# The pooled branch's output projection as 512-column products whose halves ScalarE and VectorE put together

## The chip, the cores and the metric

One NeuronCore of a Trainium2 chip runs the whole program. The metric is the time of one execution in device microseconds (us), as the median of several runs. Beside the plain runs there is one profiled execution, whose trace is read below; all times in the trace are in us from the start of its span, and on this kernel the profiled execution took 0.03% more than the median.

## The reference, cut to what matters

The program is two small transformer-like blocks in a row, each of two layers, over 256 tokens of width 1024, all in float32. The change touches the two attention layers of the first block. What they compute after the attention itself is this:

```python
pool_out = jnp.einsum('bsgc,gcd->bsgd', pooled, w_pool).reshape(B, S, POOL_WIDTH) * pool_scale
...
merged = jax.nn.sigmoid(g_pool) * (pool_out @ w_a) + jax.nn.sigmoid(g_attn) * (attn_out @ w_b)
return merged @ w_o
...
h = h + _token_mixer(_rmsnorm(h, norm1[layer]), ...)
h = h + _conv_ffn(_rmsnorm(h, norm2[layer]), w_up[layer], ...)
```

`pool_out @ w_a` (256 tokens x 1024 by 1024 x 1024) is the product that the change rewrites. `w_b`, `w_a`, `w_o` and then the feed-forward's `w_up` follow one another in the kernel, and each needs the one before it.

## The kernel before

**Products.** Every product is split in two so that float32 accuracy survives TensorE's faster fp32r form: a value is a high part (rounded to fp32r) and a low part (what is left), and a product is high x high + high x low + low x high. Weights arrive by DMA in blocks of 128 x 2048 (one entry of `PLAN` each, 1 MB, in the order of use) into four buffers `raw`. For each block ScalarE writes the high part (`split` at L1060, `w_hi`, three buffers), then VectorE the low part (`split` at L1467, `w_lo`, over the raw buffer). SyncE starts the load of block i when the product of block i-4 is done, ScalarE splits block i once that of block i-3 is done. So on both engines a `split_next(i)`, which makes the parts of block i+3, stands in a hand-written order between the steps that read out block i.

**Two forms of a block.** A block of 256 output columns over 8 chunks of 128 inputs has two output tiles of 128. The plain form (`gemm`, L573) runs, for each tile and chunk, three products of 256 columns (all 256 tokens): 2 x 8 x 3 = 48, into one PSUM bank. The form with halves (`gemm_halves`, L600 and L604) keeps the input's high and low part side by side, so that one product of 512 columns does the high weights with both, and one of 256 columns the low weights with the high input; chunks are taken in pairs, two products of 512 and then two of 256. That is 2 x 8 x 2 = 32 products into two banks, one for each tile, and each bank holds two halves of 256 columns that still have to be added. In q, k and the feed-forward's up blocks, which have this form, ScalarE copies the second halves from PSUM to SBUF and VectorE adds the first halves to them (`add_halves`, L1540). `wa`, `wo`, `g` and others have the plain form.

**Banks.** The planner in `make_plan` gives each block the bank among those allowed for its form that was read out longest ago; TensorE waits on `read_out` before it writes to it again. Banks 0 to 3 are the tensor `gemm`, 4 to 7 `aux`.

**The stage.** In each attention layer TensorE runs two blocks `wb`, four blocks `wa`, four blocks `wo` (numbers 0 to 3 here) and then the feed-forward's blocks, `up_a0` first. For block j of `wa`:

- VectorE (L1705 to L1712): `gated` reads the block from PSUM and multiplies it with the pooled branch's gate (L1595, `gate_p`); the sum with the attention branch goes to `tmp` (L1709); `lo` forms the low part of the pair of chunks 2j and 2j+1 (L1476, `pl`); then the split of `wa` j+3 (for j = 1 to 3 that is `wo` 0 to 2).
- ScalarE (L1192 to L1194): first the same block's split, then `hi` (L1073, `ph`), the high part of `tmp`, halfway between L1709 and L1476.

`wo` 0 begins when `wa` 3 is done. It takes its inputs in pairs of chunks as they become ready (`x_ready`): first chunks 0 to 5 of both tiles, which is 36 of the 48 products, and then chunks 6 and 7, the pair that comes from `wa` 3.

For each block of `wo`, VectorE adds it to the residual stream (`add_h`, L1534), ScalarE writes the scaled high part of the pair of chunks (L1085, two instructions), its squares (L1087) and the split of `wo` j+3, and VectorE the low part (L1490) and its own split (L1467). These are `up_a0`'s inputs, which it too takes in pairs, first chunks 0 to 5 of both tiles and then chunks 6 and 7.

Of the kernel before, what the change touches and what calls it, by code (L numbers as in the profile page):

```python
# [69 lines left out]
def ftiles(cols, kc, x0=0):  # L70
    return [(t * S, "f", [(c, x0 + c) for c in range(kc)], t * P, P, 0) for t in range(cols // P)]
# [11 lines left out]
def make_plan():  # L83
    plan = []

    def ffn(n):
        for j in range(PAIRS):
            plan.append(Block("up_a", n, 256, DC, htiles(256, DC), 2, halves=True))
            plan.append(Block("up_g", n, 256, DC, htiles(256, DC), 2, halves=True))
        for j in range(4):  # L90
            for k, (c0, kc) in enumerate(((0, 8), (8, 8), (16, 6))):
                plan.append(Block("down", n, 256, kc, htiles(256, kc, c0), 2, k == 0, k == 2, True))

    for layer in range(2):
        for kind in "vqkug":
            if kind == "v":
                for j in range(6):
                    plan.append(Block("v", layer, 512, 4, ttiles(512, 4, 4 * (j % 2)), 2, j % 2 == 0, j % 2 == 1))
                continue
            if kind in "qk":  # L100
                plan += [Block(kind, layer, 256, DC, htiles(256, DC), 2, halves=True) for _ in range(6)]
                continue
            plan += [Block(kind, layer, 256, DC, ftiles(256, DC), 1) for _ in range({"u": 4, "g": 6}[kind])]
        pool = [((2 * g + t) * S, "f", [(2 * g + c, 2 * g + c) for c in range(2)], t * P, P, 0)
                for g in range(4) for t in range(2)]
        plan.append(Block("pool", layer, 256, DC, pool, 0))
        plan += [Block("g", layer, 256, DC, ftiles(256, DC), 1) for _ in range(2)]
        plan += [Block("wb", layer, 512, 4, ftiles(512, 4), 2) for _ in range(2)]
        plan += [Block("wa", layer, 256, DC, ftiles(256, DC), 1) for _ in range(4)]
        plan += [Block("wo", layer, 256, DC, ftiles(256, DC), 1) for _ in range(4)]  # L110
        ffn(layer)
    for kind in ("eu", "eu", "ef", "ef", "eq", "eq", "ei", "ei", "eg", "eg", "glu"):
        if kind == "glu":
            plan.append(Block("glu", 0, 512, 4, ftiles(512, 4, 4), 2))
        else:
            plan.append(Block(kind, 0, 256, DC, ttiles(256, DC) if kind == "ei" else ftiles(256, DC), 1))
    plan += [Block("eo", 0, 512, 4, ftiles(512, 4, 4 if j < 2 else 0), 2, j < 2, j >= 2, fixed=2 * (j % 2))
             for j in range(4)]
    ffn(2)
    plan += [Block("mp", 0, 256, DC, ftiles(256, DC), 1) for _ in range(3)]  # L120
    uq = [Block("uq", 0, 384, 3, ftiles(384, 3, 3), 2) for _ in range(4)]
    uk = [Block("uk", 0, 512, 2, ftiles(512, 2), 2) for _ in range(2)]
    uv = [Block("uv", 0, 512, 2, ttiles(512, 2), 2) for _ in range(2)]
    plan += [uk[0], uv[0], uq[0], uq[1], uk[1], uq[2], uv[1], uq[3]]
    plan += [Block("mo", 0, 256, DC, ftiles(256, DC), 1) for _ in range(4)]
    ffn(3)

    out, last, bank = 0, [0] * 8, 0  # L130
    for b in plan:
        b.freed = 0
        if b.start and b.banks:
            free = (0, 2, 6) if b.halves else {1: (0, 1, 2), 2: (0, 2), 4: (0,)}[b.banks]
            bank = min(free, key=lambda k: max(last[k:k + b.banks])) if b.fixed is None else b.fixed
            b.freed = max(last[bank:bank + b.banks])
        bank = bank if b.fixed is None else b.fixed
        b.bank = bank
        if b.stop and b.banks:
            out += 1  # L140
            b.out = out
            for k in range(bank, bank + b.banks):
                last[k] = out
    return plan
# [68 lines left out]
def two_blocks_kernel(nc, a):  # L213
    ctx = ExitStack()
    with ctx:
# [42 lines left out]
        ub = tile("ub", r_hid + 36 * K, [P, DC, S + 2 * PADT])  # L258
        ph = tile("ph", r_hid, [P, DC, S], F32R)
        pl = tile("pl", r_hid + 8 * K, [P, DC, S], F32R)  # L260
        po_h = tile("po_h", r_hid + 16 * K, [P, DC, S], F32R)
        po_l = tile("po_l", r_hid + 36 * K, [P, DC, S], F32R)
        gate_p = tile("gate_p", r_gate, [P, DC, S])
        gate_a = tile("gate_a", r_gate + 8 * K, [P, DC, S])
        lg = tile("lg", r_att, [P, S + 2 * NC])
# [261 lines left out]
        def _(pe):  # L527
# [174 lines left out]
            def mixer(layer):  # L702
# [37 lines left out]
                for j in range(2):  # L740
                    gemm(first("wb", layer) + j, ao_h, ao_l)
                for j in range(4):
                    gemm(first("wa", layer) + j, po_h, po_l, {0: (x_ready, 1), 4: (x_ready, 1)} if j == 0 else ())
                for j in range(4):
                    gemm(first("wo", layer) + j, ph, pl, BY_PAIR if j == 0 else ())
                ffn(layer, {j: lambda j=j: s5_part(j) for j in range(9)} if layer else {})
# [303 lines left out]
        def _(act):  # L1050
# [104 lines left out]
            def mixer(layer):  # L1155
# [41 lines left out]
                    gate(layer, 6 + j)  # L1197
                split_all(first("wb", layer), 2)
                for j in range(4):
                    split_next(first("wa", layer) + j)  # L1200
                    hi(ph[:, 2 * j:2 * j + 2, :], tmp[:, 2 * j:2 * j + 2, :], 0.5)
                feed_after(first("wo", layer), named(f"norm2.{layer}"))

            me.take(ones_ready)
# [253 lines left out]
        def _(v):  # L1458
# [156 lines left out]
            def mixer(layer):  # L1615
# [88 lines left out]
                ia = first("wa", layer)  # L1704
                for j in range(4):  # L1705
                    g = gate_p[:, 2 * j:2 * j + 2, :].rearrange("p c s -> p (c s)")
                    gated(g, g, psum(ia + j), read_out)
                    me.settle()
                    me.give(v.tensor_tensor(tmp[:, 2 * j:2 * j + 2, :], gate_a[:, 2 * j:2 * j + 2, :],  # L1709
                                            gate_p[:, 2 * j:2 * j + 2, :], ALU.add), x_f32)  # L1710
# [817 lines left out]
```

How the kernel before makes its waits and increments, by code:

```python
    def take(self, sem, events=1):  # L205
        self.taken[sem.name] = self.taken.get(sem.name, 0) + events
        self.eng.wait_ge(sem, self.taken[sem.name])
# [1 line left out]
    def settle(self):  # L209
        self.eng.wait_ge(*self.last)
# [225 lines left out]
        @block.sync  # L436
# [21 lines left out]
            def weights(i):  # L458
                b = PLAN[i]
                if i >= RAW:
                    sp.wait_ge(mm_done, i - RAW + 1)
                load(raw[i % RAW][:, 0:b.used],
                     a["weights"][OFFSETS[i] * P:OFFSETS[i + 1] * P].rearrange("(p n) -> p n", p=P), raw_in[i % RAW])
# [10 lines left out]
            def store_table(k):  # L474
                sp.wait_ge(tab_copied, k + 1)
                if k:
                    load(ctab_dram.rearrange("h p n -> p h n"), ctab[:, :, :], tab_out[k])
                else:
                    load(tab_dram.rearrange("h p n -> p h n"), tab.rearrange("p h r n -> p h (r n)"), tab_out[k])
# [1 line left out]
            def load_bias(c):  # L481
                if c == 0:
                    for s_ in tab_out:
                        sp.wait_ge(s_, 16)
                    sp.wait_ge(s5_kept, 1)
                rows, q, n = slice(NC * (c % 2), NC * (c % 2) + NC), c // 2, 2 * NC
                for k in range(CLASS):
# [15 lines left out]
                    load(s5_bc[:, :, :, :], a["s5_b"], s5b_in)  # L504
                if i == first("v", 1) + 1:
                    sp.wait_ge(v_made, 1)
                    load(v_dram, s5_made.rearrange("p r g c q n -> p (r g c q n)"), v_out)
# [476 lines left out]
            def head_read(hd):  # L984
                pe.wait_ge(pv_read, heads_before + hd + 1)
```

## Time and profile before

| | |
|---|---|
| median of 3 runs | 1483.77 us (1483.75 to 1484.26) |
| the profiled execution | 1484.17 us |
| its span in the trace | 1482.4 us |
| TensorE busy | 1470.4 us, 99% of the span |
| VectorE, ScalarE, GpSimd busy | 76%, 53%, 33% |
| granted TensorE clock | 0.998 of 2.4 GHz |

In the views below PE is TensorE, DVE VectorE, ACT ScalarE, POOL GpSimd. A matmul's recorded duration includes its way through the array and overlaps its neighbours, so what a product costs TensorE is read from the distance between starts, not from the duration. In the timeline a row stands for one instruction or several of a kind (the count is behind the x), with its start and length in us, and in brackets how long its engine had been idle before it and on whom it had waited.

### The profile page before, as it was taken

To read this page: it belongs to the slowest core of one execution; us is meant where nothing else is said; L and a number is where in the kernel's file an instruction comes from. 1 tells how busy PE (TensorE), PEld (TensorE's weight loads), DVE (VectorE), ACT (ScalarE), POOL (GpSimd) and SP (SyncE) were. 2 spreads that over 40 slices of the span, in tenths; PEclk is the share of its full clock that TensorE was granted. 3 is DMA by queue.
4 is the path that set the end of the run, shared out by engine and by line. 5 is a ranking of instruction groups with operands and counts; after the bars stand their busy time and mean duration, and the time that the engine had idled before them with its cause. 6 is when DMAs were issued, how large, how long until landed. Compare 5 with 4: busy or idle time off the path is not lost.

```text
span 1482.4 us, 24158 instructions
## 1 busy us (share of the span) xinstructions
PE 1470.4 (99%) x10278; PEld 1328.7 (90%) x10278; DVE 1125.5 (76%) x1172; ACT 791.3 (53%) x915; POOL 486.0 (33%) x295
## 2 busy tenths in 40 slices
PE   9999999999999999999999999999999999999997
PEld 7889999888888889999888889998888899988886
DVE  7867666798787867666889676978987558788853
ACT  6544544666544344544766547356665446765632
POOL 2306200254698508000255744002454000135410
PEclk9999999999999999999999999999999999999999
DMA  7675354555556574366555454335555534355552
GB/s 271 233 221 184 128 178 178 181 189 199 180 189 252 189 256 143 143 235 238 189 189 182 160 180 172 117 118 191 178 196 184 185 132 160 143 184 185 192 185 78
DMA packets 48587, 269.97 MB, mean 182 GB/s; under 512 B 11488, under 2 KB 14816, under 8 KB 19552
## 3 DMA queue, kind: packets, MB, share of 16 engines
q1 hardware_dynamic: 48480, 268.43, 51.5%
q8 instruction: 81, 1.33, 0.4%
q14 instruction: 26, 0.21, 0.0%
HBM read 261.59 MB, written 6.82 MB: 181 GB/s over the span
## 4 chain that ended last, share of the span: by engine, by line
PE 95%; DVE 2%; ACT 1%; DMA 0%; issue 0%; SPq 0%; DVEq 0%; ACTq 0%
PE gemm L573 29%; PE gemm L600 26%; PE gemm L604 13%; PE aux L600 13%; PE aux L604 6%; PE aux L573 1%; PE aux L626 1%; DVE x_two L1490 1%; PE gemm L685 1%; DVE w_lo L1467 1%; ACT w_hi L1060 1%; PE aux L805 0%; PE gemm L1001 0%; PE gemm L687 0%; PE aux L662 0%; PE aux L675 0%
## 5 line engine op out<-in xcount | busy, mean ns | idle before, releaser
L1467 DVE TENSOR_TENSOR w_lo<-raw,w_hi 128x2048 fp32r<-128x2048 f32 (+2 forms) x246 | 579.5, 2359 | 145.9 <-ACT w_hi L1060 144.5
L1060 ACT ACTIVATE w_hi<-raw 128x2048 fp32r<-128x2048 f32 (+2 forms) x246 | 457.2, 1859 | 217.2 <-PE gemm L573 110.6
L600 PE MATMUL gemm<-x_two,w_hi 128*128 128x512 f32 x928 | 291.9, 396 | 0.5 <-DVE w_lo L1467 0.5
L573 PE MATMUL gemm<-x_two,w_hi 128*128 128x256 f32 x1184 | 216.8, 285 | 0.0
L604 PEld LDWEIGHTS gemm<-x_two,w_lo 128*128 128x128 f32 x928 | 174.3, 188 | 41.2
L2179 POOL TENSOR_TENSOR tmp<-tmp 128x512 f32<-128x512 f32 x24 | 38.0, 1584 | 468.1 <-ACT tmp L1087 455.3
L573 PEld LDWEIGHTS gemm<-x_two,w_hi 128*128 128x128 f32 x1184 | 184.4, 192 | 0.4
L604 PE MATMUL gemm<-x_two,w_lo 128*128 128x256 f32 x928 | 182.3, 278 | 0.0
L2301 POOL TENSOR_TENSOR cv<-cv,rstd 128x512 f32<-128x512 f32 x44 | 115.5, 2624 | 180.5 <-ACT cv L1140 180.5
L573 PE MATMUL gemm<-x_two,w_lo 128*128 128x256 f32 x592 | 167.4, 283 | 0.0
L600 PE MATMUL gemm<-y_two,w_hi 128*128 128x512 f32 x528 | 166.3, 396 | 0.0
L600 PE MATMUL aux<-x_two,w_hi 128*128 128x512 f32 x512 | 161.0, 396 | 0.0
L2304 POOL TENSOR_TENSOR y_two<-cv,y_two 128x512 fp32r<-128x512 f32 x44 | 108.5, 2465 | 103.2 <-ACT y_two L1120 103.2
L600 PEld LDWEIGHTS gemm<-x_two,w_hi 128*128 128x128 f32 x928 | 141.4, 189 | 1.0 <-DVE w_lo L1467 0.9
L604 PEld LDWEIGHTS gemm<-y_two,w_lo 128*128 128x128 f32 x528 | 99.2, 188 | 23.5
L604 PEld LDWEIGHTS aux<-x_two,w_lo 128*128 128x128 f32 x512 | 96.2, 188 | 22.7
L573 PEld LDWEIGHTS gemm<-x_two,w_lo 128*128 128x128 f32 x592 | 113.4, 192 | 0.0
L1562 DVE SCALAR_TENSOR_TENSOR cv<-ar,par,cv 128x255 f32<-128x255 f32 (+1 forms) x176 | 108.2, 655 | 6.2 <-ACT cv L1134 4.7
L604 PE MATMUL gemm<-y_two,w_lo 128*128 128x256 f32 x528 | 103.7, 278 | 0.0
L604 PE MATMUL aux<-x_two,w_lo 128*128 128x256 f32 x512 | 100.6, 278 | 0.0
L600 PEld LDWEIGHTS gemm<-y_two,w_hi 128*128 128x128 f32 x528 | 80.3, 189 | 0.0
L1116 ACT ACTIVATE low<-gemm 128x512 f32<-128x512 f32 x56 | 33.4, 596 | 86.4 <-PE gemm L604 86.3
(384 smaller groups left out, 2713.0 us busy)
## 6 DMA issues: line engine op xcount, KB each, us to landing
raw<-in_weights SPq DMA_DIRECT2D x222, 1024.0 KB, 4.8
raw<-in_weights SPq DMA_DIRECT2D x16, 768.0 KB, 4.3
raw<-in_weights SPq DMA_DIRECT2D x8, 512.0 KB, 4.5
raw<-in_weights SPq DMA_DIRECT2D x4, 576.0 KB, 3.6
s_inputs<-s_made SPq DMA_DIRECT2D x1, 2048.0 KB, 9.3
s_outputs<-s_cw SPq DMA_DIRECT2D x1, 2048.0 KB, 11.2
s_v<-s_inputs SPq DMA_DIRECT2D x1, 2048.0 KB, 9.3
s_cw<-s_outputs SPq DMA_DIRECT2D x1, 2048.0 KB, 10.5
```

What stands on the lines that cost most here:

```text
L573: mm = pe.matmul(out, lhs, rhs, start=fresh and m == 0, stop=end and m == 2, skip_group_check=True)
L600: pe.matmul(dst[:, off:off + BANK], wh[:, wc, c0:c0 + P], both[:, xc, :, :], start=b.start and wc == 0, stop=b.stop and k + 2 == len(pairs ...
L604: mm = pe.matmul(dst[:, off:off + S], wl[:, wc, c0:c0 + P], both[:, xc, 0, :], start=False, stop=b.stop and k + 2 == len(pairs), skip_grou ...
L626: mm = pe.matmul(A[:, o:o + S], ones[:, :], by_class(src[:, c, :]) if classes else src[:, c, :], start=c == 0, stop=c == count - 1, skip_g ...
L685: pe.matmul(G[:, o:o + P], va[:, t, n], pt[:, t, :], start=t == 0, stop=False, skip_group_check=True)
L1060: me.give(act.activation(w_hi[i % SPL][:, 0:n], raw[i % RAW][:, 0:n], ACT.Copy), w_hi_ready)
L1116: me.give(act.activation(low[:, k % 2, :, :], halves_of(psum(i + k))[1], ACT.Copy), low_ready)
L1467: me.give(v.tensor_tensor(w_lo[i % RAW][:, 0:n], raw[i % RAW][:, 0:n], w_hi[i % SPL][:, 0:n].bitcast(F32), ALU.subtract), w_lo_ready)
L1562: ins = v.scalar_tensor_tensor(out=c[:, t, o0:o1], in0=x[:, t, o0 + sh:o1 + sh], scalar=vec(f"conv{k}.{n}", 2 * j + t), in1=c[:, t, o0:o1] ...
L2179: me.give(g.tensor_tensor(out, x, y, op), s)
L2301: me.give(g.tensor_tensor(c, c, scale, ALU.mult), act_scaled)
L2304: me.give(g.tensor_tensor(yl[:, 2 * j:2 * j + 2, :], c, yh[:, 2 * j:2 * j + 2, :].bitcast(F32), ALU.subtract), y_ready)
```

## The change

The four `wa` blocks of each attention layer take the form with halves: `htiles` instead of `ftiles`, two banks instead of one, `gemm_halves` instead of `gemm`. The pooled branch's input `po` becomes one tile that spans the old places of `po_h` and `po_l`, so that both parts can be one operand; high and low part of a chunk are two runs of 256 values that lie 20 KB apart. ScalarE gets, for each block, one copy of the second halves into the block's part of `tmp`, ahead of the split and of `hi`; for the last block the split comes after `hi` instead of before it. VectorE gets one `add_halves` for each block, in place in `tmp`, and `gated` then reads `tmp` instead of PSUM. The planner allows these blocks banks 0 and 2 only; blocks after them move between banks 0 to 3.

```diff
-        plan += [Block("wa", layer, 256, DC, ftiles(256, DC), 1) for _ in range(4)]
+        plan += [Block("wa", layer, 256, DC, htiles(256, DC), 2, halves=True) for _ in range(4)]
...
-            free = (0, 2, 6) if b.halves else {1: (0, 1, 2), 2: (0, 2), 4: (0,)}[b.banks]
+            free = ((0, 2) if b.kind == "wa" else (0, 2, 6)) if b.halves else {1: (0, 1, 2), 2: (0, 2), 4: (0,)}[b.banks]
...
-        po_h = tile("po_h", r_hid + 16 * K, [P, DC, S], F32R)
-        po_l = tile("po_l", r_hid + 36 * K, [P, DC, S], F32R)
+        po = tile("po", r_hid + 16 * K, [P, 2, 20 * K // 4], F32R)
+        po_two = po[:, :, 0:DC * S].rearrange("p q (c s) -> p c q s", c=DC)
+        po_h, po_l = po_two[:, :, 0, :], po_two[:, :, 1, :]
...
-                    gemm(first("wa", layer) + j, po_h, po_l, {0: (x_ready, 1), 4: (x_ready, 1)} if j == 0 else ())
+                    gemm_halves(first("wa", layer) + j, po_two, {0: (x_ready, 1), 4: (x_ready, 1)} if j == 0 else ())
...
                 for j in range(4):
-                    split_next(first("wa", layer) + j)
+                    me.give(act.activation(tmp[:, 2 * j:2 * j + 2, :], halves_of(psum(first("wa", layer) + j))[1], ACT.Copy),
+                            low_ready)
+                    if j < 3:
+                        split_next(first("wa", layer) + j)
                     hi(ph[:, 2 * j:2 * j + 2, :], tmp[:, 2 * j:2 * j + 2, :], 0.5)
+                split_next(first("wa", layer) + 3)
...
-                    gated(g, g, psum(ia + j), read_out)
+                    x = tmp[:, 2 * j:2 * j + 2, :]
+                    add_halves(x, ia + j, x)
+                    me.settle()
+                    gated(g, g, x.rearrange("p c s -> p (c s)"))
```

On ScalarE, around the last two `wa` blocks of the first layer, the kernel before has these instructions (`w_hi` rows are splits, `ph` is `hi`, the last rows are the work on `wo` 0):

```order
L1060 ACTIVATE w_hi_55<-raw_51 128x2048 [waits mm_done,raw_in2]
L1073 ACTIVATE ph<-tmp 128x512 [waits x_f32]
L1060 ACTIVATE w_hi_53<-raw_52 128x2048 [waits mm_done,raw_in3]
L1073 ACTIVATE ph<-tmp 128x512 [waits x_f32]
L1085 ACTIVATE x_two<-h,par 128x256 [waits read_out]
```

At the same place the changed kernel has these:

```order
L1201 ACTIVATE tmp<-gemm 128x512 [waits mm_done]
L1061 ACTIVATE w_hi_55<-raw_51 128x2048 [waits mm_done,raw_in2]
L1074 ACTIVATE ph<-tmp 128x512 [waits x_f32]
L1201 ACTIVATE tmp<-gemm 128x512 [waits mm_done]
L1074 ACTIVATE ph<-tmp 128x512 [waits x_f32]
L1061 ACTIVATE w_hi_53<-raw_52 128x2048 [waits mm_done,raw_in3]
L1086 ACTIVATE x_two<-h,par 128x256 [waits read_out]
```

A copy has come ahead of each block's other work, and the last split (into `w_hi_53`, the weights of `wo` 2) has moved behind the last `ph`.

On VectorE the same place, from the last `wa` block to the first of `wo`, reads in the kernel before:

```order
L1595 SCALAR_TENSOR_TENSOR gate_p<-gate_p,gemm 128x512
L1709 TENSOR_TENSOR tmp<-gate_a,gate_p 128x512
L1476 SCALAR_TENSOR_TENSOR pl<-tmp,ph 128x512
L1467 TENSOR_TENSOR w_lo_59<-raw_52,w_hi_53 128x2048
L1534 TENSOR_TENSOR h<-h,gemm 128x512
```

and in the changed one:

```order
L1545 TENSOR_TENSOR tmp<-tmp,gemm 128x512
L1600 SCALAR_TENSOR_TENSOR gate_p<-gate_p,tmp 128x512
L1717 TENSOR_TENSOR tmp<-gate_a,gate_p 128x512
L1481 SCALAR_TENSOR_TENSOR pl<-tmp,ph 128x512
L1472 TENSOR_TENSOR w_lo_59<-raw_52,w_hi_53 128x2048
L1539 TENSOR_TENSOR h<-h,gemm 128x512
```

One instruction has come in at the head; the order of the others is as it was.

## Rows read from the trace of the kernel before

**Rows 1.** The page, busy time by engine, DMA issues, and the chain that ended last.

```profile
PE 1470.4 (99%) x10278; PEld 1328.7 (90%) x10278; DVE 1125.5 (76%) x1172; ACT 791.3 (53%) x915; POOL 486.0 (33%) x295
...
PE 95%; DVE 2%; ACT 1%; DMA 0%; issue 0%; SPq 0%; DVEq 0%; ACTq 0%
...
raw<-in_weights SPq DMA_DIRECT2D x222, 1024.0 KB, 4.8
```

**Rows 2.** Windows: stretch, its length, busy us (x count) by engine, PEclk.

```profile
218.80:241.84 23.04, 23.04 (x194) 23.04 (x193) 16.34 (x14) 9.23 (x7) 0.00 (x0) 1.00 0.52 183
...
277.00:282.57 5.57, 5.57 (x34) 4.86 (x33) 3.77 (x7) 4.40 (x5) 0.00 (x0) 1.00 0.54 188
655.34:678.38 23.04, 23.04 (x195) 23.04 (x194) 16.34 (x14) 9.22 (x7) 0.00 (x0) 1.00 0.53 183
```

**Rows 3.** Timeline of all engines, first layer, where a q block follows another.

```profile
81.50 0.63 PE L600 MATMUL aux<-x_two,w_hi 128*128 128x512 f32 x2
...
81.75 0.60 ACT L1164 ACTIVATE low<-gemm 128x512 f32<-128x512 f32 x1 [3.16 <-PE gemm L604]
...
82.25 1.91 ACT L1060 ACTIVATE w_hi<-raw 128x2048 fp32r<-128x2048 f32 x1
82.46 0.69 DVE L1540 TENSOR_TENSOR low<-low,gemm 128x512 f32<-128x512 f32 x1 [1.54 <-ACT low L1164]
```

**Rows 4.** Timeline of DVE, first layer, from the last wa block on.

```profile
242.04 0.69 DVE L1595 SCALAR_TENSOR_TENSOR gate_p<-gate_p,gemm 128x512 f32<-128x512 f32 x1 [0.34 <-PE gemm L573]
242.77 0.69 DVE L1709 TENSOR_TENSOR tmp<-gate_a,gate_p 128x512 f32<-128x512 f32 x1
244.57 0.69 DVE L1476 SCALAR_TENSOR_TENSOR pl<-tmp,ph 128x512 fp32r<-128x512 f32 x1 [1.11 <-ACT ph L1073]
245.18 2.28 DVE L1467 TENSOR_TENSOR w_lo<-raw,w_hi 128x2048 fp32r<-128x2048 f32 x1
247.81 0.69 DVE L1534 TENSOR_TENSOR h<-h,gemm 128x512 f32<-128x512 f32 x1 [0.34 <-PE gemm L573]
...
251.79 2.29 DVE L1467 TENSOR_TENSOR w_lo<-raw,w_hi 128x2048 fp32r<-128x2048 f32 x1 [1.36 <-ACT w_hi L1060]
254.00 0.68 DVE L1534 TENSOR_TENSOR h<-h,gemm 128x512 f32<-128x512 f32 x1
...
266.40 0.68 DVE L1534 TENSOR_TENSOR h<-h,gemm 128x512 f32<-128x512 f32 x1
268.13 0.88 DVE L1490 SCALAR_TENSOR_TENSOR x_two<-h,par,x_two 128x256 fp32r<-128x256 f32 x2 [1.05 <-ACT x_two L1085]
```

**Rows 5.** Timeline of ACT, the same stretch.

```profile
242.10 1.92 ACT L1060 ACTIVATE w_hi<-raw 128x2048 fp32r<-128x2048 f32 x1 [3.32 <-PE gemm L573]
243.93 0.61 ACT L1073 ACTIVATE ph<-tmp 128x512 fp32r<-128x512 f32 x1
...
249.34 0.61 ACT L1087 ACTIVATE tmp<-h 128x512 f32<-128x512 f32 x1
249.86 1.90 ACT L1060 ACTIVATE w_hi<-raw 128x2048 fp32r<-128x2048 f32 x1
```

**Rows 6.** Timeline of PE: wo 0 begins; up_a0's sixth group of four products, and its seventh.

```profile
241.84 0.28 PE L573 MATMUL gemm<-ph,w_hi 128*128 128x256 f32 x1
...
268.37 0.63 PE L600 MATMUL aux<-x_two,w_hi 128*128 128x512 f32 x2
...
269.06 0.73 PE L600 MATMUL aux<-x_two,w_hi 128*128 128x512 f32 x2
```

**Rows 7.** Timeline of DVE and of PE in the second layer, at the same places.

```profile
684.34 0.69 DVE L1534 TENSOR_TENSOR h<-h,gemm 128x512 f32<-128x512 f32 x1 [0.34 <-PE gemm L573]
...
705.60 0.73 PE L600 MATMUL aux<-x_two,w_hi 128*128 128x512 f32 x2
```

**Rows 8.** One line's instructions in two stretches, ns min/median/max: scattered and plain operand.

```profile
L626 PE MATMUL aux<-tmp,ones x4: 617/630/633, 22.4 to 23.7; 128*128 128x256 f32 x4
...
L626 PE MATMUL aux<-tmp,ones x4: 379/379/381, 270.6 to 271.2; 128*128 128x256 f32 x4
```

## The prediction, on record before the changed kernel ran

> **What bounds the kernel now.** I read the page first. TensorE is busy for 99% of the span and makes up 95% of the chain that ended last [rows 1]. So a gain has to come out of TensorE's own time, and a loss from a place where it begins to wait. Next come the windows [rows 2]. The four `wa` blocks of the first layer take 23.04 us, 5.76 each, which is 48 products 0.12 us apart; the second layer's take the same. A block in the form with halves takes 5.57 us (8 groups of four products in the feed-forward). TensorE's clock is granted in full in all of these stretches, at the 2.4 GHz level.
>
> Then the timelines of VectorE and ScalarE, since `wa` ends in a hand-over: its results have to come back as the input of `wo`. The reader is to see two things there. In the `wa` stage VectorE still waits for TensorE: 0.34 us before the add of `wo` 0, at 247.81 [rows 4]. From that add on it is the other way round: the adds of `wo` 0, 1 and 3 start at 247.81, 254.00 and 266.40, which is 6.19 or 6.20 us a block against TensorE's 5.76, because add, ScalarE's work, ScalarE's split and VectorE's split follow one another (VectorE waits 1.36 us for ScalarE's split at 251.79). The last low part is ready at 268.13 + 0.88 = 269.01. TensorE comes to the seventh group of `up_a0`, which needs it, at 269.06, and that group's row is 0.73 us long where the sixth's is 0.63 [rows 6]: **the hand-over is already just late, by 0.1 us**. Whatever delays the add of `wo` 0 reaches TensorE in full; whatever TensorE saves before it is waited away again. The second layer has the same rows 436.53 or 436.54 us later [rows 7].
>
> **The change, part by part.** All times are of the first layer, on the clock of the trace before.
>
> TensorE. Four blocks of 5.57 us instead of 5.76 save 0.76 us: `wa` 3 ends at 218.80 + 22.28 = 241.08 instead of 241.84 [rows 2, 6]. This takes the price of the feed-forward's halves for `wa`'s. The one difference is the operand in two runs of 1 KB that lie apart, which no row of before has. Its nearest rows are on one side the feed-forward's operand in one run (no cost), on the other a product that reads every fourth value, whose recorded duration is 630 ns against 379 [rows 8], 0.25 us more. I take no cost, since one jump in 512 values is far nearer to none than to a jump at every value. The Trainium skill's page SBUF — State Buffer, section Door 1: The DMA port swizzle, says that each access that crosses to a new 16-byte line pays; by it two long runs cross no more lines than one, and the sum stays.
>
> The saving itself can be put against a rule. The row gives 0.19 us a block. The Trainium skill's page TensorE: Matmul & The Clock Gate, section Back-to-back issue gap, puts an isolated product at N/2.4 + 2.5 ns; by that 48 products of 256 columns would take 5.24 us, and 16 of 512 with 16 of 256 would take 5.20, an estimate that leaves 0.04 us a block. The rows have 5.76 and 5.57, so I go by the rows.
>
> ScalarE and VectorE. The q blocks show the new pattern: next block's first product at 81.50, copy at +0.25, ScalarE's split 0.50 behind the copy, VectorE's add 0.71 behind it [rows 3]. So `wa`'s add comes 0.96 us after the block's end; before, `gated` came after 0.20 us. From there: `gated` 0.73 later and the sum another 0.73 later (the distance 242.04 to 242.77), the sum lasts 0.69, a hand-over 0.03 (243.93 + 0.61 to 244.57), `hi` 0.61, hand-over 0.03, the split 0.61 behind the start of `lo`, and the next instruction 2.21 behind the start of the split (251.79 to 254.00) [rows 4, 5]. ScalarE's split, 1.91 us, is over by 0.75 + 1.91 = 2.66, before the sum is at 3.11, so here it delays nothing. The weights' DMA has a block's time and takes 4.8 us [rows 1]. VectorE's round is 0.73 + 0.73 + 0.69 + 0.03 + 0.61 + 0.03 + 0.61 + 2.21 = 5.64 us, more than the new block's 5.57: it falls behind by 0.07 a block, 0.21 by the fourth.
>
> `wa` 3 therefore: add at 241.08 + 0.96 + 0.21 = 242.25, `gated` 242.98, sum 243.71 to 244.40, `hi` 244.43 to 245.04, `lo` 245.07 to 245.76. `wo` 0 needs it after 36 products, at 241.08 + 36 x 0.12 = 245.40: **a first wait of some 0.4 us**, new. It costs nothing by itself, because something later is worse.
>
> The moved split. Before, the split for `wo` 2 began at 242.10, ahead of `hi`, and was done when VectorE came to it at 245.18. Now it stands behind the last `hi`: start 244.43 + 0.52 (as 249.34 to 249.86), length 1.90, end 246.85 [rows 5]. What is queued behind VectorE's wait for it is VectorE's split at 246.88, and behind that the add of `wo` 0, at 246.88 + 2.21 = 249.09. TensorE would have allowed it at 241.08 + 5.76 + 0.4 + 0.21 = 247.45. Before, it was at 247.81: **1.28 us later**.
>
> From there on it is the old chain, engine for engine, and all of it shifts: low part ready at 270.29, TensorE at the seventh group by 241.08 + 5.76 + 0.4, three more blocks (17.28) and six groups (4.18), at 268.70: a wait of 1.6 us. The gain is in this already. The feed-forward after it, its squares and its splits hang on the same chain and shift with it. The banks cost nothing: `wa` 2 and 3 wait for adds that end some 4 us before they begin. Sum: 2 layers x 1.28 = **2.56 us slower**. The profiled execution would go from 1484.17 to 1486.7; it stood 0.40 above the median, which goes from 1483.77 to **1486.3**.
>
> **The rivals.**
>
> *The hand-over is hidden.* If the lateness did not reach `up_a0`, the gain would show whole: 2 x 0.76 = 1.52 us, 1482.3. For it speaks that VectorE is busy for only 16.34 of the 23.04 us of `wa`'s stage [rows 2]; the 0.1 us at 269.06 and the 6.19 us round speak against it. Chance 0.14, with all mixtures down to half of the forecast's loss.
>
> *The products give nothing back and the chain is paid in full.* If `wa`'s blocks stay at 5.76 us, VectorE's 5.64 fits, and the add of `wo` 0 comes 0.96 + 0.73 + 0.73 + 0.69 + 0.03 + 0.52 + 1.90 + 0.03 + 2.21 = 7.80 us after `wa` 3 instead of 247.81 - 241.84 = 5.97: 1.83 a layer, 3.7 in all, 1487.4. This decides once the two runs cost 0.012 us for each of 16 products. Against it stands the row of 5.57; for it, that no row has two runs. Chance 0.10. The Trainium skill's formula above lands near this one: with 0.04 us a block it makes 2 x (1.83 - 0.16) = 3.3 us.
>
> *The two runs are read like scattered values.* At 0.25 us for each of 16 x 8 products, 32 us, about 1516. Chance 0.02: the row for it jumps at each value.
>
> **How the numbers follow.** The forecast has 0.74. Ten hand-overs of a few hundredths of a us each leave it 0.4 us a layer either way, 1485.5 to 1487.1. The range that leaves out no more than 2 in 10 takes in the second rival and some mixtures: 1484.6 to 1487.8. A measurement of this kernel tells about 0.2% from no change, 3.0 us: slower begins at 1486.74 and faster at 1480.80. Faster is hardly there (0.02, below the first rival's time); slower takes the second and third rival and the upper part of the forecast's own range, 0.12 + 0.14 = 0.26; the rest, 0.72, is within.
>
> **What would show it.** Right: `wa` blocks 5.57 us apart; a gap in TensorE of some 0.4 us after 36 products of `wo` 0 and of some 1.6 us before the seventh group of `up_a0`, in both layers; VectorE's split before the add of `wo` 0 waiting for ScalarE by more than 0.5 us; that add some 8.0 us after `wa` 3, against 5.97. Wrong: an add of `wo` 0 that waits for TensorE, an `up_a0` without a wait, blocks at 5.76, or a feed-forward whose start is late but whose end is not.

## The result, and the profile after

| | before | after |
|---|---|---|
| median of the runs made side by side, us | 1483.88 (1483.03 to 1484.77) | 1486.32 (1485.47 to 1487.30) |
| ratio after / before | | 1.0017, 95% interval 1.0011 to 1.0023 |
| profiled execution, us | 1484.17 | 1486.19 |
| its span, us | 1482.4 | 1484.4 |
| mean granted TensorE clock | 0.998 | 0.999 |

Three single executions were disturbed (3726.63 us of the changed kernel, 1588.03 of the kernel before, 1795.53 of the kernel before with three early splits, below); they stand in no range and no ratio, and no median moves by more than 0.03 us without them. The change costs 2.44 us by the medians, 0.17%: a real difference by the interval, yet within the 0.2% that the prediction counted as no change. 1486.3 us had been forecast.

The page of the changed kernel: busy time by engine, and the shares of the chain that ended last.

```profile
PE 1469.6 (99%) x10150; PEld 1322.0 (89%) x10150; DVE 1130.7 (76%) x1180; ACT 795.8 (54%) x923; POOL 486.3 (33%) x295
...
PE 89%; DVE 6%; ACT 3%; issue 1%; DMA 0%; SPq 0%; DVEq 0%; ACTq 0%
```

Beside [rows 1]: 128 products are gone, 64 in each layer, and TensorE is busy 0.8 us less. VectorE and ScalarE have 8 more instructions each. The chain shows where it went: TensorE's share falls from 95 to 89%, VectorE's rises from 2 to 6 and ScalarE's from 1 to 3. The end now hangs on hand-overs for longer. Such a share counts which engine was last, not what was lost; the waits say what was lost.

The waits of TensorE in the changed kernel (line, who is waited for, total us, times, longest):

```profile
PE aux L601 <- DVE x_two L1495: 2.7, 2, 1.4
...
PE gemm L574 <- DVE pl L1481: 0.4, 2, 0.2
```

Two waits on `x_two` in `up_a0`, two on `pl` in `wo` 0. They lie in TensorE's timeline (start, us, line and operation, and in brackets the idle time before it and who ended it), first layer but for the last row:

```profile
240.55 0.28 PE L574 MATMUL gemm<-ph,w_hi 128*128 128x256 f32 x1
...
244.75 0.28 PE L574 MATMUL gemm<-ph,w_lo 128*128 128x256 f32 x1
245.24 0.39 PE L574 MATMUL gemm<-ph,w_hi 128*128 128x256 f32 x1 [0.21 <-DVE pl L1481]
...
268.01 0.40 PE L605 MATMUL aux<-x_two,w_lo 128*128 128x256 f32 x2
269.76 0.74 PE L601 MATMUL aux<-x_two,w_hi 128*128 128x512 f32 x2 [1.35 <-DVE x_two L1495]
...
271.28 1.03 PE L627 MATMUL aux<-tmp,ones 128*128 128x256 f32 x4
...
707.58 0.73 PE L601 MATMUL aux<-x_two,w_hi 128*128 128x512 f32 x2 [1.34 <-DVE x_two L1495]
```

The bracket is shorter than the delay, since a product's recorded length reaches past the start of the next one. Counted by starts: the product at 245.24 was due 0.12 us after 244.75, at 244.87, and is 0.37 late. The seventh group of `up_a0` was due at 268.01 + 0.23 = 268.24 (a pair of that kind takes 0.23) and is 1.52 late. The second layer's is 437.82 us behind the first's, where before it was 436.54 [rows 6, 7]: 1.28 us more.

The stage of the four `wa` blocks and the stretch behind the wait, as windows (stretch, length, busy us and count of PE, PEld, DVE, ACT, POOL, then the granted clock, DMA share, GB/s):

```profile
218.26:240.55 22.29, 22.29 (x131) 19.45 (x129) 17.03 (x17) 11.04 (x10) 0.00 (x0) 1.00 0.53 189
270.00:276.00 6.00, 6.00 (x34) 5.21 (x34) 4.80 (x3) 5.20 (x5) 0.85 (x1) 1.00 0.48 178
```

The four blocks take 22.29 us, 5.57 each, against 23.04 [rows 2], and behind the wait of 1.35 us the clock is granted at 1.00, the 2.4 GHz level. This execution comes to `wa` 0 at 218.26, 0.54 us earlier than the one before (218.80), ahead of the first changed instruction. Times of the two executions are compared from there: the seventh group, 0.70 later in the trace (269.76 against 269.06), is 1.24 later counted from `wa` 0, 51.50 us behind it instead of 50.26. Behind that group nothing is made up. From the product at 271.28, the first behind `up_a0`, to the second layer's `wa` 0 it is 384.81 us (384.78 before), and from the same product of the second layer to TensorE's last product 763.42 (763.43 before).

VectorE, the last `wa` block and the hand-over:

```profile
241.67 0.68 DVE L1545 TENSOR_TENSOR tmp<-tmp,gemm 128x512 f32<-128x512 f32 x1
...
243.11 0.69 DVE L1717 TENSOR_TENSOR tmp<-gate_a,gate_p 128x512 f32<-128x512 f32 x1
244.50 0.69 DVE L1481 SCALAR_TENSOR_TENSOR pl<-tmp,ph 128x512 fp32r<-128x512 f32 x1 [0.70 <-ACT ph L1074]
246.30 2.29 DVE L1472 TENSOR_TENSOR w_lo<-raw,w_hi 128x2048 fp32r<-128x2048 f32 x1 [1.11 <-ACT w_hi L1061]
248.51 0.68 DVE L1539 TENSOR_TENSOR h<-h,gemm 128x512 f32<-128x512 f32 x1
...
268.82 0.88 DVE L1495 SCALAR_TENSOR_TENSOR x_two<-h,par,x_two 128x256 fp32r<-128x256 f32 x2 [1.04 <-ACT x_two L1086]
```

and ScalarE beside it:

```profile
240.75 0.60 ACT L1201 ACTIVATE tmp<-gemm 128x512 f32<-128x512 f32 x1 [1.93 <-PE gemm L605]
243.83 0.63 ACT L1074 ACTIVATE ph<-tmp 128x512 fp32r<-128x512 f32 x1 [2.48 <-DVE tmp L1717]
244.37 1.90 ACT L1061 ACTIVATE w_hi<-raw 128x2048 fp32r<-128x2048 f32 x1
```

Three things are to be seen against [rows 4, 5]. VectorE's split (246.30) now waits 1.11 us for ScalarE's, where before it followed on `pl` without a gap. The add of `wo` 0 (248.51) no longer waits for TensorE: it comes 248.51 - 240.55 = 7.96 us after the end of `wa` 3, against 5.97. And ScalarE stands idle for 2.48 us ahead of the last `ph`: the 1.90 us split that comes behind it would have fitted into that gap.

### The profile page after: what moved, and what is told of

It reads as the page before. It is cut to its first block, busy times and chain, and to the rows that moved or that the text cites. A ratio compares the mean times of both kernels' runs of the same rounds, so it can differ in the third digit from the quotient of the medians.

```text
span 1484.4 us, 23926 instructions
## 1 busy us (share of the span) xinstructions
PE 1469.6 (99%) x10150; PEld 1322.0 (89%) x10150; DVE 1130.7 (76%) x1180; ACT 795.8 (54%) x923; POOL 486.3 (33%) x295
## 4 chain that ended last, share of the span: by engine, by line
PE 89%; DVE 6%; ACT 3%; issue 1%; DMA 0%; SPq 0%; DVEq 0%; ACTq 0%
PE gemm L601 27%; PE gemm L574 23%; PE gemm L605 13%; PE aux L601 12%; PE aux L605 6%; DVE w_lo L1472 3%; ACT w_hi L1061 2%; PE aux L574 1%; PE aux L627 1%; PE gemm L686 1%; DVE x_two L1495 1%; PE aux L806 0%; PE gemm L1002 0%; ACT x_two L1086 0%; PE gemm L688 0%
## 5 line engine op out<-in xcount | busy, mean ns | idle before, releaser
L2312 POOL TENSOR_TENSOR y_two<-cv,y_two 128x512 fp32r<-128x512 f32 x44 | 105.4, 2395 | 101.8 <-ACT y_two L1121 101.8
L601 PEld LDWEIGHTS aux<-x_two,w_hi 128*128 128x128 f32 x512 | 78.0, 189 | 3.2 <-DVE x_two L1495 3.1
```

Source lines behind the costliest of these rows:

```text
L601: pe.matmul(dst[:, off:off + BANK], wh[:, wc, c0:c0 + P], both[:, xc, :, :], start=b.start and wc == 0, stop=b.stop and k + 2 == len(pairs ...
L2312: me.give(g.tensor_tensor(yl[:, 2 * j:2 * j + 2, :], c, yh[:, 2 * j:2 * j + 2, :].bitcast(F32), ALU.subtract), y_ready)
```

## The experiments

Kernels made from the changed one are compared with it (1486.32), the others with the kernel before; every ratio is against the kernel before, run beside them, whose median was 1483.74 to 1483.79 there and 1483.88 beside the changed kernel. So a difference of two medians carries a few tenths of a us of scatter. A part of it arises before the stage: the profiled executions come to `wa` 0 at 217.89 to 220.00 us. The time from `wa` 0 to the seventh group of `up_a0` in the profiled execution leaves that part out, and is given beside the medians; it is called the run-up (50.26 us in both layers before, 51.50 and 51.49 in the changed kernel's two layers).

### The moved split, put back

```diff
-                    if j < 3:
-                        split_next(first("wa", layer) + j)
+                    split_next(first("wa", layer) + j)
                     hi(...)
-                split_next(first("wa", layer) + 3)
```

> The changed kernel with ScalarE's last split (the weights of wo 2) put back ahead of the last hi, the rest as changed. My theory: the moved split is what delays VectorE's add of wo 0. With it back, VectorE splits right behind lo and the add starts 2.82 us after lo instead of 4.01 (the changed kernel's trace: lo at 244.50, the add at 248.51), 1.19 us earlier in each layer, and TensorE's wait before the seventh group of up_a0 shrinks from some 1.7 us to some 0.5. Time 2.4 us below the changed kernel, about 1483.9, the kernel before within 0.3. Rival: the loss comes from the copy and the added add, that is from results that come 0.76 us later and from VectorE's longer round: then the time stays near 1486.3.

Measured: 1483.62 us (1483.14 to 1484.54), ratio 1.0001 (0.9992 to 1.0009). ScalarE, VectorE and TensorE of that kernel, first layer:

```profile
241.14 1.91 ACT L1061 ACTIVATE w_hi<-raw 128x2048 fp32r<-128x2048 f32 x1
243.73 0.63 ACT L1074 ACTIVATE ph<-tmp 128x512 fp32r<-128x512 f32 x1 [0.69 <-DVE tmp L1715]
```

```profile
244.39 0.69 DVE L1479 SCALAR_TENSOR_TENSOR pl<-tmp,ph 128x512 fp32r<-128x512 f32 x1 [0.70 <-ACT ph L1074]
245.00 2.28 DVE L1470 TENSOR_TENSOR w_lo<-raw,w_hi 128x2048 fp32r<-128x2048 f32 x1
247.21 0.68 DVE L1537 TENSOR_TENSOR h<-h,gemm 128x512 f32<-128x512 f32 x1
```

```profile
267.91 0.40 PE L605 MATMUL aux<-x_two,w_lo 128*128 128x256 f32 x2
268.45 0.73 PE L601 MATMUL aux<-x_two,w_hi 128*128 128x512 f32 x2
```

The split is over before `ph` can start, `ph` comes no later for it, and VectorE's split follows on `pl` at once. The seventh group was due at 268.14 and is 0.31 late instead of 1.52. So the place of one instruction in ScalarE's queue in each layer is worth 2.70 us by the medians, 2.59 when each is set against the kernel before beside it, and 2.40 by the run-up (50.30 and 50.29). That is about as much as the whole loss.

### The moved split alone, in the kernel before

```diff
-                    split_next(first("wa", layer) + j)
+                    if j < 3:
+                        split_next(first("wa", layer) + j)
                     hi(...)
+                split_next(first("wa", layer) + 3)
```

> The kernel before with only the last split moved behind the last hi, no halves. My theory: without a split ahead of it, hi starts at 243.49 instead of 243.93, the split runs from 244.01 to 245.91 and VectorE's from 245.94, so that the add of wo 0 comes at 248.15 instead of 247.81: 0.34 us a layer, 0.7 in all, about 1484.6. Rival (the moved split costs its 1.2 us a layer whatever stands around it): 2.4 us more, 1486.3.

Measured: 1484.48 us (1483.70 to 1485.33), ratio 1.0006 (0.9997 to 1.0015); VectorE:

```profile
243.98 0.69 DVE L1478 SCALAR_TENSOR_TENSOR pl<-tmp,ph 128x512 fp32r<-128x512 f32 x1 [0.70 <-ACT ph L1073]
245.78 2.29 DVE L1469 TENSOR_TENSOR w_lo<-raw,w_hi 128x2048 fp32r<-128x2048 f32 x1 [1.11 <-ACT w_hi L1060]
247.99 0.68 DVE L1536 TENSOR_TENSOR h<-h,gemm 128x512 f32<-128x512 f32 x1
```

The same wait of 1.11 us, yet only 0.7 us in all, as expected (the interval alone would not tell it from nothing; the run-up is 50.60 in both layers, 0.34 more in each). In the kernel before, the split ahead of `ph` did keep `ph` waiting: it starts at 243.93, though the sum ended at 242.77 + 0.69 = 243.46 [rows 4, 5]. Moving it behind gives that half microsecond back, and the add of `wo` 0 had 0.34 us to spare. In the changed kernel there is neither: `ph` waits for the sum anyway. The one move is cheap in one kernel and dear in the other.

### The products alone

```diff
-                    me.give(act.activation(tmp[...], halves_of(psum(first("wa", layer) + j))[1], ACT.Copy), low_ready)
...
-                    add_halves(x, ia + j, x)
-                    me.settle()
-                    gated(g, g, x.rearrange("p c s -> p (c s)"))
+                    gated(g, g, halves_of(psum(ia + j))[0], read_out)
```

ScalarE's splits stand as in the kernel before.

> Leaves out the second halves: wa runs as products of 512 columns, but nothing copies or adds the second halves; gated reads the first halves from PSUM, and ScalarE's order is that of the kernel before. My theory: TensorE's saving of 0.76 us a layer shows whole once the hand-over is as short as before, 1.5 us below the kernel before, 1482.4. Rival (the saving is lost for another reason than the read-out, in the banks or the operand in two runs): no faster than before, 1483.9 or more.

Measured: 1482.36 us (1481.76 to 1482.95), ratio 0.9992 (0.9983 to 1.0001): 1.41 us under the kernel before, where 1.52 is the whole of TensorE's saving. The interval just takes in no change; the run-up, 49.51 us in both layers, shows the saving:

```profile
267.61 0.72 PE L601 MATMUL aux<-x_two,w_hi 128*128 128x512 f32 x2
```

This seventh group lies 49.51 behind `wa` 0, which starts at 218.10. So the saving reaches the end if the read-out is as short as it was, and neither the banks nor the operand in two runs, which stand as in the changed kernel, takes it away. From here the sum is made of measured parts:

| kernel | median, us | run-up in the first and the second layer, us |
|---|---|---|
| before | 1483.77 | 50.26, 50.26 |
| the products alone | 1482.36 | 49.51, 49.51 |
| with copy and add, split put back | 1483.62 | 50.30, 50.29 |
| changed: with the split moved | 1486.32 | 51.50, 51.49 |

By the medians: products -1.41, copy and add +1.26, the moved split +2.70; together +2.55. By the run-ups of both layers: -1.50, +1.57, +2.40; together +2.47. The change beside the kernel before measured +2.44.

### One more VectorE instruction ahead of the add of `wo` 0

```diff
                     lo(pl[...], ...)
                     ...
+                v.tensor_tensor(sq2[1], tmp[:, 0:2, :], tmp[:, 2:4, :], ALU.add)
```

Nobody reads its result: it only makes the suspected chain 0.6 us longer in each layer.

> The changed kernel with one more VectorE instruction of 128 x 512 (its result is not used) between the split and the add of wo 0. My theory: from that add on everything shifts one for one, 0.6 to 0.7 us a layer, 1.2 to 1.4 in all, about 1487.6. Rival (slack in the stage of wo or in the feed-forward takes it up): 1486.3, no change.

Measured: 1490.19 us (1487.68 to 1490.53), ratio 1.0040 (1.0026 to 1.0053), 2.6 above the forecast. The add of `wo` 0 comes at 249.09, 0.6 later, as it should, TensorE's wait grows to 1.95, and the run-up by 0.60 in each layer (52.10 and 52.09). What was not expected lies behind the wait. TensorE's timeline, and windows of 1 us each from there (PEclk is the third number from the end):

```profile
270.34 0.73 PE L601 MATMUL aux<-x_two,w_hi 128*128 128x512 f32 x2 [1.95 <-DVE x_two L1495]
...
272.42 1.91 PE L627 MATMUL aux<-tmp,ones 128*128 128x256 f32 x4
...
275.03 0.62 PE L601 MATMUL gemm<-x_two,w_hi 128*128 128x512 f32 x2
```

```profile
270.50:271.50 1.00, 1.00 (x5) 0.89 (x6) 0.00 (x0) 1.00 (x1) 0.93 (x1) 0.81 0.00 0
271.50:272.50 1.00, 1.00 (x5) 0.84 (x4) 0.85 (x1) 0.12 (x1) 0.00 (x0) 0.50 0.00 0
...
273.50:274.50 1.00, 1.00 (x3) 0.79 (x3) 0.44 (x1) 1.00 (x1) 0.00 (x0) 0.50 0.71 147
274.50:275.50 1.00, 1.00 (x7) 0.81 (x6) 0.83 (x1) 0.98 (x3) 0.00 (x0) 0.98 0.92 385
```

After the idle time the clock is granted at 0.50, the 1.2 GHz level, in three windows and parts of the two beside them, and TensorE, busy throughout, is slower in them: the four products of L627 take 1.91 us, where the changed kernel has 1.03 at 271.28, with the clock at 1.00. This wait cost more than its length.

### The same instruction with the split put back

> The run with the last split back, and one more VectorE instruction of 128 x 512 between the split and the add of wo 0. The same instruction on top of the changed kernel cost 3.9 us, where 1.2 to 1.4 were expected, and there the granted clock fell to 0.50 for some 3.5 us behind a TensorE wait of 1.95 us. My theory: the instruction itself passes on one for one, 0.6 us a layer, and the rest was the clock; here TensorE waits only 1.1 us or so, the clock stays, and the time is 1.2 above the run with the split back, about 1484.9. Rival (the instruction costs 1.9 us a layer for another reason): about 1487.5.

Measured: 1485.24 us (1485.07 to 1485.78), ratio 1.0009 (1.0001 to 1.0018). The waits on `x_two` are 1.5 us in both layers together, none above 0.7; the clock is 1.00 behind them. Against the split put back without it, that is 1.62 us more for two instructions of 0.6 on the path, 0.8 each. The run-ups are 50.88 and 50.89, longer by 0.58 and 0.60. So with the short wait the added instruction passes one for one, and the excess of 2.6 us is gone but for 0.4, which does not lie in them.

### The longer chain again, and with TensorE kept busy

The kernel with the extra instruction was run a second time. In a further one nine products of 256 columns, whose results nobody uses, stand ahead of the seventh group:

```diff
+                    if part[0] == 6 and b.kind == "up_a" and b.n < 2:
+                        for _ in range(9):
+                            pe.matmul(A[:, BANK:BANK + S], wh[:, 0, 0:P], both[:, 0, 0, :], start=True, stop=True, ...)
```

> The changed kernel with the extra VectorE instruction alone, once more, beside the run with TensorE kept busy. My theory: 1487.6 in runs in which the clock stays and about 1.5 us more for each layer in which it falls, so 1489 to 1490.6 for most. Rival (chance of one chip or one hour): 1487.6.

> The changed kernel with the extra VectorE instruction ahead of the add of wo 0, and with nine products of 256 columns (their result is not used) on TensorE in the first block's two feed-forwards, between the first six groups of up_a0 and the wait for its last pair; they take about 1.05 us of a wait of about 2.3. My theory: with some 0.9 us of idle time left the granted clock stays at full, and the time is 1.2 to 1.4 above the changed kernel, about 1487.6. Rival (the loss beyond that has nothing to do with TensorE standing still): as without the nine products, about 1490.2.

Measured: 1489.68 us (1488.47 to 1491.07), ratio 1.0043 (1.0029 to 1.0056), for the first, and 1487.72 (1487.00 to 1489.04), ratio 1.0027 (1.0017 to 1.0038), for the second. TensorE of the first, both layers, and the windows behind the two waits:

```profile
270.26 0.73 PE L601 MATMUL aux<-x_two,w_hi 128*128 128x512 f32 x2 [1.93 <-DVE x_two L1495]
...
273.33 0.62 PE L601 MATMUL gemm<-x_two,w_hi 128*128 128x512 f32 x2
...
708.63 0.92 PE L601 MATMUL aux<-x_two,w_hi 128*128 128x512 f32 x2 [1.94 <-DVE x_two L1495]
...
713.31 0.63 PE L601 MATMUL gemm<-x_two,w_hi 128*128 128x512 f32 x2
```

```profile
270.00:276.00 6.00, 5.74 (x31) 5.01 (x32) 4.53 (x3) 5.50 (x5) 1.36 (x1) 1.00 0.44 171
706.00:712.00 6.00, 4.06 (x15) 3.26 (x15) 3.59 (x5) 3.87 (x5) 1.47 (x1) 0.75 0.11 42
```

This is the cleanest reading of the price: one execution, two waits of 1.93 and 1.94 us, the same instructions behind them. In the first layer the clock stays at 1.00, and from the seventh group to the second group of the next block it is 3.07 us. In the second it falls, and the same stretch takes 4.68: **1.61 us more**. (The first run of this kernel took 275.03 - 270.34 = 4.69 in its first layer.) Two layers, each with or without a fall, span 3.2 us, about the spread of these runs; their lowest, 1487.68, is the forecast without any fall. The mean granted clocks of the ten runs go with it: 0.999 in the lowest, 0.998 from 1488.47 to 1489.68, 0.997 or 0.996 from 1490.19 up.

In the kernel with the nine products the idle time was filled (the first row is of the program's start, the last one a window behind the second layer's wait):

```profile
13.88 0.50 PE L574 MATMUL gemm<-w_hi,x_two 128*128 128x512 f32 x1 [1.65 <-DVE w_lo L1740]
...
269.99 1.24 PE L598 MATMUL aux<-x_two,w_hi 128*128 128x256 f32 x9
272.09 0.73 PE L605 MATMUL aux<-x_two,w_hi 128*128 128x512 f32 x2 [0.86 <-DVE x_two L1499]
```

```profile
707.50:713.50 6.00, 5.14 (x32) 4.48 (x31) 3.58 (x5) 4.51 (x5) 1.47 (x1) 1.00 0.25 82
```

and the clock stays at 1.00 behind it in both layers; the median is 0.12 above the 1487.6 that the longer chain alone should give. The run-ups, 52.09 and 52.08, are those of the two runs without the nine products (52.08 to 52.10), so these changed nothing ahead of the seventh group; what they changed lies behind the wait. The profiled execution was the longest of its kernel, 1489.04, with no fall behind either wait. Its first row shows another source of scatter: at the program's start TensorE waits 1.65 us for the first weights' low part, where it waits 0.36 in the changed kernel, and it comes to `wa` 0 at 220.00 us instead of 218.26.

### The split put back, and ScalarE's splits for `wo` 0 to 2 moved ahead of its wait for the add

```diff
-            def feed_after(i, g, ...):
+            def feed_after(i, g, ..., early=0):
...
+                    if j < early:
+                        split_next(i + j)
...
-                    split_next(i + step * j + step - 1)
+                    if j >= early:
+                        split_next(i + step * j + step - 1)
...
-                feed_after(first("wo", layer), named(f"norm2.{layer}"))
+                feed_after(first("wo", layer), named(f"norm2.{layer}"), early=3)
```

This was to shorten VectorE's round of 6.2 us in `wo`. Three kernels: the changed one with the split put back and this; the same with the last block's `ph` and `pl` also handed over chunk by chunk, 256 columns each, and TensorE waiting for each; and the kernel before with this alone.

> The last split back ahead of hi, and in the stage of wo ScalarE's split put ahead of the wait for VectorE's add for wo 0 to 2, so that VectorE's split no longer waits for it. My theory: the round of 6.19 us falls to TensorE's 5.76, the pair of wo 3 is ready before TensorE asks for it, and the wait at the seventh group of up_a0 goes; the wait of 0.37 us in wo 0 stays. Gain against the kernel before: 0.76 - 0.37 + 0.1 = 0.5 us a layer, 1.0 in all, about 1482.8. Rival (the stage of wo is bound by something else, or the later feed delays wo's inputs): no faster than with the split back alone, 1483.6.

> As the run with the early splits, and for the last block of wa the steps hi and lo go chunk by chunk, 256 columns each, with a wait of TensorE for each chunk. My theory: the first chunk of the last pair is ready some 0.35 us sooner, so that wo 0's wait of 0.37 us nearly goes: 0.6 to 0.7 us below the run with the early splits, about 1482.2, and 1.6 below the kernel before. Rival (the second chunk is late instead, or VectorE falls behind by its two shorter instructions): no faster than that run, 1482.8.

> The kernel before with only ScalarE's early splits in the stage of wo. My theory: it takes away the 0.1 us of each layer at the seventh group of up_a0 and nothing else, 0.2 us in all, about 1483.6, which can't be told from no change. Rival (the round of 6.19 us costs more than that wait shows): 1 us or more.

Measured: 1485.18 us (ratio 1.0009, 1.0000 to 1.0018), 1484.46 (1.0007, 0.9998 to 1.0016) and 1485.44 (1.0013, 1.0004 to 1.0022). All three missed, by 1.8 to 2.4 us. The round did shrink at first; then two things took the gain. VectorE, GpSimd and ScalarE of the first kernel (ScalarE in both layers):

```profile
250.30 2.29 DVE L1473 TENSOR_TENSOR w_lo<-raw,w_hi 128x2048 fp32r<-128x2048 f32 x1
...
256.05 3.39 DVE L1473 TENSOR_TENSOR w_lo<-raw,w_hi 128x2048 fp32r<-128x2048 f32 x1
```

```profile
255.81 1.47 POOL L2188 TENSOR_TENSOR tmp<-tmp 128x512 f32<-128x512 f32 x1 [99.34 <-ACT tmp L1088]
```

```profile
258.54 1.92 ACT L1061 ACTIVATE w_hi<-raw 128x2048 fp32r<-128x2048 f32 x1 [2.87 <-DMA raw<-in_weights]
...
696.57 1.92 ACT L1061 ACTIVATE w_hi<-raw 128x2048 fp32r<-128x2048 f32 x1 [4.39 <-DMA raw<-in_weights]
```

The split on VectorE now begins while GpSimd works on the squares, and takes 3.39 us instead of 2.29. And ScalarE, a step ahead, arrives before the weights: it waits 2.87 us for their DMA in the first layer and 4.39 in the second. The kernel before with `early=3` has the same rows (3.39 us; 4.31 us for the DMA). The loss lies in the second layer alone: the run-ups of the three are 50.23, 49.81 and 50.26 us in the first layer and 51.75, 51.42 and 51.94 in the second. Both layers have the split of 3.39, so the longer wait for the weights is what differs: there (first kernel) a transfer of 2 MB is issued at 683.49, and the weights' load issued at 688.88 takes 7.7 us instead of 4.7. That the one slows the other was not tested. The hand-over by chunks did its part: TensorE's wait in `wo` 0 is gone, and the time is 0.7 lower for it (0.42 and 0.33 by the run-ups).

### By chunk, and only the first of the splits early

The misses said what to keep: `early=1`, a split that has its weights in time and no GpSimd beside it. In the changed kernel with the split put back and the hand-over by chunk, and in the kernel before:

```diff
-                feed_after(first("wo", layer), named(f"norm2.{layer}"), early=3)
+                feed_after(first("wo", layer), named(f"norm2.{layer}"), early=1)
```

> As the run by chunks, but ScalarE's split goes early for wo 0 only, where GpSimd has no sum of squares yet and the weights are there. My theory: the runs with three early splits lost to two things that their traces show, VectorE's splits of 3.39 us beside GpSimd's instruction instead of 2.29 (wo 1 and 2), and in the second layer a wait of 4.4 us for the weights' DMA. Without them the round of wo 0 is 5.6 us instead of 6.2 and the others stay, so that the last pair is ready 0.6 us sooner in each layer than with the split back alone: 1.2 below 1483.6, about 1482.4, 1.4 below the kernel before. Rival (the early split costs something else): no faster than 1483.6.

> The kernel before with ScalarE's early split for wo 0 only. My theory: there TensorE waits 0.1 us in each layer, so no more than 0.2 us in all can come of it, about 1483.6, and what the run by chunks with one early split gains more than that is the halves' own. Rival (the gain is the schedule's and not the halves'): as fast as that run, 1482.4.

Measured: 1482.15 us (1481.70 to 1482.77), ratio 0.9988 (0.9979 to 0.9997), and 1483.31 (1482.92 to 1483.54), ratio 0.9997 (0.9988 to 1.0006). VectorE and TensorE of the first:

```profile
247.22 0.68 DVE L1542 TENSOR_TENSOR h<-h,gemm 128x512 f32<-128x512 f32 x1
...
252.44 0.68 DVE L1542 TENSOR_TENSOR h<-h,gemm 128x512 f32<-128x512 f32 x1
```

```profile
267.58 0.40 PE L605 MATMUL aux<-x_two,w_lo 128*128 128x256 f32 x2
267.81 0.63 PE L601 MATMUL aux<-x_two,w_hi 128*128 128x512 f32 x2
```

The first two adds are 5.22 us apart instead of 6.2, which is all the slack that the chain needed: the seventh group (267.81) follows on the sixth at the usual 0.23 us, and no wait on `x_two` or `pl` is left in `wo` and `up_a0`. This version is 1.6 us faster than the kernel before and 4.2 faster than the change as it was made, a small gain whose interval just excludes none; its run-ups are 49.50 and 49.51 us, as short as those of the products alone. The early split alone gives the old kernel 0.45 us, which its interval does not tell from nothing; in its trace the product behind `up_a0` comes 0.1 us sooner in each layer (51.66 behind `wa` 0 against 51.76 and 51.75), as expected. What the early split gives without the chunks was not tried.

## Why the prediction was right

Its steps, one by one:

- **The block in halves at 5.57 us, an operand in two distant runs for nothing.** Right: 22.29 us for four. The products alone gave back 1.41 of 1.52 us by the medians and 1.50 by the run-ups. The rivals that rest on dearer products fall with it. The formula for an isolated product in the Trainium skill (TensorE: Matmul & The Clock Gate, section Back-to-back issue gap) gave an estimate of 0.04 us saved a block. The trace does not agree with that: it shows 0.19.
- **VectorE's round of 5.64.** Right: the adds of the four blocks are 5.64 or 5.65 us apart, and the last add at 241.67 lies 1.12 behind the end of `wa` 3, where 0.96 + 0.21 = 1.17 was forecast.
- **A first wait of 0.4 in `wo` 0 that costs nothing by itself.** Right in size, 0.37 by starts in the first layer; the second layer has the same wait. That it costs nothing by itself follows from the later wait, which is longer; no run takes it out of the changed kernel alone.
- **The split for `wo` 2 decides.** Right, and tested directly. VectorE's split waits 1.11 us for it, the add of `wo` 0 comes 7.96 after `wa` 3 (8.0 forecast), and with the split put back 2.70 us are gone by the medians, 2.40 by the run-ups.
- **All of it reaches TensorE.** Right: the seventh group is 1.52 us late (1.6 forecast), the run-ups are 1.24 and 1.23 us longer (1.28 forecast), 2.44 by the medians (2.56 forecast), and the feed-forward behind starts and ends late by the same.
- **The hidden hand-over** fails at the point named against it: the chain from the add of `wo` 0 on has no slack. The extra instruction shows it in the kernel with the split put back, where two instructions of 0.6 us cost 1.62.

That the median met the forecast of 1486.3 to 0.02 us is partly luck: the kernel before alone moved by 0.14 between its medians, and the forecast added 2.56 to 1483.77 where the result was 2.44 on top of 1483.88. The steps above are not luck; each was met within 0.1 us.

Two things the prediction did not see. It priced the moved split together with the rest and did not say that it buys nothing: in the changed kernel ScalarE has 2.48 us of idle time ahead of the last `ph`, and the reasoning used for the earlier blocks (a split 0.50 behind the copy is over before the sum) held for the last one too. And it took a wait of TensorE to cost its own length. At 1.35 us of idle time that was so; the kernel with 0.6 us more showed that it need not be. Had the chain been that much longer, a forecast of this kind would have been too low by up to 3.2 us (an estimate, 1.61 in each of two layers), and the prediction had no term for it.

## What to carry to other kernels

When a stage's products get cheaper but its read-out gains an instruction, price the hand-over of the stage's last block to the next stage, along the exact order of the strict queues; here the products gave 1.5 us, the longer read-out took about as much back, and one instruction put behind a waiting one in each layer took 2.4 (by the run-ups). Weight preparation that depends on nothing in the stage belongs ahead of the instruction that waits, unless the trace shows that it delays that instruction; and a step moved earlier needs its data earlier too, and may meet another engine on the way.

## What the runs showed of the hardware

- **A wait of TensorE can cost its clock too.** After 1.93 to 1.95 us of idle time the clock was granted at 0.50 (1.2 GHz) in some cases and at 1.00 in another, in the same execution; where it fell, the work behind it took 1.61 us longer. After 1.35 us (the changed kernel), 0.86 us (nine products in the gap) and 1.59, 1.75 and 1.51 us (the three kernels with `early=3`, second layer) it stayed at 1.00 in the profiled executions. What decides between falling and not at equal idle time, these runs do not show.
- **A GpSimd instruction can hold up one of VectorE.** A 128x2048 VectorE instruction of 2.29 us took 3.39 when a GpSimd instruction of 1.47 us had begun 0.24 us ahead of it; 1.10 us more, where 255.81 + 1.47 - 256.05 = 1.23 us of GpSimd's instruction were left. The Trainium skill (SBUF — State Buffer, section SBUF: two separate sides) says that a VectorE instruction with two operands in SBUF and a GpSimd instruction that reads SBUF take one pair of ports in turn, each for its whole length, the first comer first. The trace agrees, to 0.13 us.
- **A split can come too early.** With its split put one step earlier, ScalarE waited 2.87 us for the weights' DMA in the first layer and 4.39 in the second, though in the kernel before DMA had 0% of the chain that ended last [rows 1].
